# Where TensorE turns the feed-forward activations of the first two layers: after each row block's products, or both after the last one

## What was changed

For pieces 1 to 10 of both feed-forward blocks, the turns of row block 0 move from behind the fourth part of the down products to behind the eighth and last, directly ahead of the turns of row block 1. The transposes are the same and as many.

```diff
                             elif last and k == 1:
                                 ins.then_inc(summed.sem, 1)
-                            if j < n_it and d == dn - 1 and at % 4 == 3:
-                                a_turn(j, b)
+                            if j < n_it and d == dn - 1 and at == 7:
+                                a_turn(j, 0)
+                                a_turn(j, 1)
```

## What the kernel has to compute

```python
def swiglu(h, w_gate, w_up, w_down):
    return (jax.nn.silu(h @ w_gate) * (h @ w_up)) @ w_down

for i in range(DEPTH):                      # DEPTH = 2
    ...                                     # h = h + attention
    h = h + swiglu(rmsnorm(h, norm_ffn[i]), ffn_w_gate[i], ffn_w_up[i], ffn_w_down[i])
    gate = jax.nn.sigmoid(rmsnorm(h, norm_ple[i]) @ ple_w_gate[i])
    h = h + gate * (p[i] @ ple_w_proj[i])
```

## The kernel as it stood

| what | value |
| --- | --- |
| time, median of 3 runs | 996.93 us (996.74 to 998.97) |
| the profiled execution, its own time | 997.15 us |
| its span in the profile | 995.3 us |
| granted TensorE clock, mean | 0.998 of full speed |
| busy: TensorE (PE) | 984.1 us, 99% |
| busy: VectorE (DVE) | 644.9 us, 65% |
| busy: ScalarE (ACT) | 506.2 us, 51% |

### One profiled run, no edit

How to read it: one execution, slowest core, us unless ns; L and a number is a source line. 1 busy time by engine, 2 the same in 40 slices (tenths; PEclk the granted TensorE clock), 3 DMA queues, 4 the chain that set the end, 5 groups by cost and what they waited for, 6 DMA issues and landing times.

```text
span 995.3 us, 14663 instructions
## 1 busy us (share of the span) xinstructions
PE 984.1 (99%) x5874; PEld 858.4 (86%) x5874; DVE 644.9 (65%) x1015; ACT 506.2 (51%) x751; POOL 131.6 (13%) x207
## 2 busy tenths in 40 slices
PE   8999999999999999999999999999999999999997
PEld 8999788888888898888888888889889999999995
DVE  6878776555556887656755555578665967545554
ACT  7676654444445565645534344465654455344442
POOL 2300995900000000000000000013600000000000
PEclk9999999999999999999999999999999999999999
DMA  9954579856554574334755555545543338555511
GB/s 292 255 197 139 146 170 221 275 174 205 176 193 162 169 247 136 105 108 148 239 185 195 186 184 197 174 175 169 191 144 111 111 109 285 173 190 191 184 71 43
DMA packets 113668, 174.78 MB, mean 176 GB/s; under 512 B 6152, under 2 KB 74768, under 8 KB 113600
## 3 DMA queue, kind: packets, MB, share of 16 engines
q1 hardware_dynamic: 107168, 165.43, 52.0%
q0 software_dynamic: 6272, 8.15, 3.5%
q10 hardware_dynamic: 160, 0.27, 0.1%
HBM read 172.77 MB, written 1.05 MB: 175 GB/s over the span
## 4 chain that ended last, share of the span: by engine, by line
PE 95%; DVE 3%; ACT 1%; DMA 1%; issue 0%; SPq 0%
PE bank L1051 29%; PE bank L1052 28%; PE bank L1053 28%; PE bank L1173 2%; PE bank L1066 1%; PE bank L1203 1%; DVE wl L1591 1%; PE bank L1294 1%; PE bank L1233 1%; PE bank L1239 1%; PE bank L1227 1%; PE bank L1183 1%; DMA h<-in_x_dram 1%; PE bank L1206 0%; DVE v_reg L1644 0%
## 5 line engine op out<-in xcount | busy, mean ns | idle before, releaser
L1591 DVE TENSOR_TENSOR wl<-raw,wh 128x2048 fp32r<-128x2048 f32 x152 | 348.8, 2302 | 172.9 <-ACT wh L626 172.8
L626 ACT ACTIVATE wh<-raw 128x2048 fp32r<-128x2048 f32 x152 | 288.0, 1909 | 107.7 <-PE bank L1053 107.7
L1051 PE MATMUL bank<-wh,xh 128*128 128x512 f32 (+2 forms) x664 | 250.2, 377 | 0.0
L1052 PE MATMUL bank<-wl,xh 128*128 128x512 f32 (+2 forms) x664 | 245.3, 369 | 0.0
L1053 PE MATMUL bank<-wh,xl 128*128 128x512 f32 (+2 forms) x664 | 245.2, 369 | 0.0
L1051 PE MATMUL bank<-xh,wh 128*128 128x256 f32 (+1 forms) x672 | 194.8, 290 | 0.2
L1052 PE MATMUL bank<-xl,wh 128*128 128x256 f32 (+1 forms) x672 | 190.4, 283 | 0.0
L1053 PE MATMUL bank<-xh,wl 128*128 128x256 f32 (+1 forms) x672 | 190.4, 283 | 0.0
L1053 PEld LDWEIGHTS bank<-wh,xl 128*128 128x128 f32 (+1 forms) x664 | 124.4, 187 | 22.2
L1051 PEld LDWEIGHTS bank<-wh,xh 128*128 128x128 f32 (+1 forms) x664 | 124.4, 187 | 22.0 <-issue 1.4
L1052 PEld LDWEIGHTS bank<-wl,xh 128*128 128x128 f32 (+1 forms) x664 | 124.6, 188 | 20.2
(11 more groups left out here) (257 smaller groups left out, 880.3 us busy)
## 6 DMA issues: line engine op xcount, KB each, us to landing
raw<-in_w_ff_dram SPq DMA_DIRECT2D x32, 1024.0 KB, 5.3
raw<-in_ffn_w_gate_dram SPq DMA_DIRECT2D x44, 512.0 KB, 4.0
raw<-in_ffn_w_up_dram SPq DMA_DIRECT2D x44, 512.0 KB, 5.0
raw<-in_ffn_w_down_dram SPq DMA_DIRECT2D x22, 1024.0 KB, 5.0
raw<-in_na_w_qkv_dram SPq DMA_DIRECT2D x12, 1024.0 KB, 5.1
raw<-in_w_in_dram SPq DMA_DIRECT2D x12, 1024.0 KB, 5.2
raw<-in_da_w_qkv_dram SPq DMA_DIRECT2D x8, 1024.0 KB, 10.2
raw<-in_ple_w_gate_dram SPq DMA_DIRECT2D x8, 1024.0 KB, 5.0
```

The lines of the kernel that those rows point to most:

```text
L626: nc.scalar.activation(wh[:, i % RING, :], raw[:, i % RAW, :], ACT.Copy).then_inc(s_hi, 1)
L1051: nc.tensor.matmul(dst, lh, rh, start=start, stop=False, skip_group_check=True)
L1052: nc.tensor.matmul(dst, lh, rl, start=False, stop=False, skip_group_check=True)
L1591: nc.vector.tensor_tensor(wl[:, i % RING, :], raw[:, i % RAW, :], wh[:, i % RING, :].bitcast(F32), ALU.subtract).then_inc(s_lo, 1)
```

## On the chip

The edit hardly moved the run time (+0.15%).

With the change the kernel takes 998.39 us (median of 20 runs, 997.91 to 1000.41) against 996.89 us before (20 runs, 996.46 to 998.97): a ratio of 1.0015, with a 95% interval of 1.0009 to 1.0021. It is slower by about 1.5 us (0.9 to 2.1), which is within 0.3%.

A forecast was written before the change was run, and what follows sets the result against it. The prediction took TensorE to bound the kernel, busy 99% of the span. From 996.93 us it subtracted 0.4 for joined groups and added 1.8 for two new waits: 998.3 us, range 997.0 to 999.7.

The forecast's parts named there:

- TensorE bounds the blocks, so only its own stream counts: Feed-forward blocks: TensorE is busy 99% of the span, so only changes to its own stream count, unless a wait appears.
- Joining saves about 0.02 us a piece, 0.4 us in all: Ten pieces in each block: two groups of two transposes cost 0.50 us, one of four 0.48; 0.4 us saved.
- The last piece has no cover; a new wait near 0.9 us a block: Piece 10: row block 0's way 1.25 us, plus 0.1 restart, less 0.48 for the group; 1.8 us in both blocks.
- The strongest other way: End of each block: VectorE in a weight split, waits about 3.2 us, 1003 us; slower by over 0.3% got 0.09.
- The sum: Whole kernel: 996.93 less 0.4 saved plus 1.8 for new waits gives 998.3 us, within 0.3% (chance 0.87).

## Afterwards

### Why the prediction was right

The main cause: a feed-forward block is worked off in 11 pieces of its hidden columns. In each of the two blocks the last piece's down products follow its turns with no other work between, and with both turns behind the last product of the piece before, TensorE waits for row block 0's way through ScalarE (copy) and VectorE (low part): its next product starts 1.05 us late. With the turns of only that last piece joined, the kernel took 999.0 us and the two blocks 2.01 us more than before; with the last piece turned as before and pieces 1 to 9 joined, they took 0.37 us less. The two effects add up to +1.64 us, and the whole change shows +1.63 in its trace and +1.5 (0.9 to 2.1) in its time.

- *TensorE bounds the blocks, so only its own stream counts.* Held. Row block 0's later copies in pieces 1 to 9 cost nothing: with these pieces joined and the last one left alone, TensorE waited for no low part, and the ratio to the kernel before was 1.0000.
- *Joining saves about 0.02 us a piece, 0.4 us in all.* Held: 0.37 us over 18 joined groups, 0.021 each, which would be 0.41 over 20. The number came from piece 0, where the kernel before already turned both row blocks in one group; that it is small is what decided the sign of the sum.
- *The last piece has no cover; a new wait near 0.9 us a block.* The mechanism held, the size was a little short: 1.0 us a block. The way from the start of the turns to the end of the low part, 1.25 us as read from the trace before, was right (1.26 us with row block 0 turned one part, three products, ahead of row block 1). Off was the rest of the term: 0.1 us was allowed for the restart, a guess that no row stood for, and 0.48 us was subtracted for a group without a wait. The restart took 0.15 us (the product started 1.40 us after the turns). Of the 0.48 only 0.35 lies between the turns and the next product; the other 0.13 is the slower pace of the products behind a group, and that is paid behind a wait as well (nine products from the waiting one on took 2.16 us, against 2.04 at 0.227 each). So the delay is 1.40 - 0.35 = 1.05 us a block. The prediction also put row block 0's turns 2.97 us ahead of the first product that needs them; that is the distance to row block 1's turns, to the product it was 3.10 (642.83 to 645.93), and no term used it.
- *The strongest other way: VectorE caught in a 2.3 us weight split when the copy is done, 1003 us.* It did not happen: in the second block of the trace after, the split ahead ended at 644.89 us (642.60 plus 2.29), and VectorE then idled 1.47 us until the copy came.
- *The sum.* +1.4 forecast, +1.5 measured: 998.3 against 998.39 us. That it came within 0.1 us is partly luck. Unrounded, its terms give +1.34 (two waits of 0.87 less 0.4), against +1.63 in the trace; both errors of the wait made it too small, and the measured +1.5 has an interval of 0.9 to 2.1.

That the wait is the length of this one way, and not a cost of the joined group, is shown by turning row block 0 of the last piece one part, three products, ahead of row block 1, with pieces 1 to 9 joined: the time from its turns to the first product stayed at 1.41 us while the delay of that product fell from 1.05 to 0.36 us, and the two blocks then took 0.27 us more than before in place of 1.63.

With row block 0 turned that one part ahead, the low part ended at 645.38 us (644.96 plus 0.42), the weight load of the waiting product began at 645.50 and the product at 645.53. So 0.12 of the 0.15 us of the restart belong to no instruction in the trace. The Trainium skill, page Perfetto Trace Analysis, section Per-instruction lifecycle, says that waiting for a semaphore and its propagation lie outside the window that the profiler reports. The trace agrees in so far as nothing of TensorE was issued in those 0.12 us; what they consist of no run here shows.

### What to carry to other kernels

When a loop's steps are moved later because the next iteration gives them cover, look at the last iteration by itself: there the cover is missing, and two uncovered waits of 1 us outweighed twenty savings of 0.02. What a merged group saves is best read from a place where the kernel already has one; what a lost lead costs is the whole way from the producer's start to the consumer's next start, gaps between engines included, less the work left in between. Joining the pieces with cover alone keeps the saving, but at 0.4 us of 997 it is below what these runs can resolve.

One way to shorten the uncovered way was not tried. The kernel has TensorE wait for the low part ahead of the first product, but of each three products (`wh,ah`, `wl,ah`, `wh,al` on the timeline) only the third reads it. If the first two waited for ScalarE's copy alone, they could start about 0.4 us sooner, an estimate from the 0.42 us that VectorE takes for the low part.

### What the runs showed of the hardware beyond that

A pair of transposes more in a group costs nearly as much as a pair by itself: a group of two takes 0.25 us out of TensorE's stream, one of four 0.48 us, so breaking the stream one time fewer brought just 0.021 us. Only a part of that lies ahead of the next product, which starts 0.14 us behind the start of a group of two and 0.35 us behind that of a group of four; the rest is the slower pace of the products that follow.

The list of waits understated this wait. It counts from the modelled end of the transposes (0.60 us after their start), so a delay of 1.05 us reads as 0.81; and the delay of 0.36 us a block that was left with row block 0 turned one part ahead isn't listed at all (the page shows 0.2 us of idle time in both blocks together, with nothing named that ended it). The starts on the timeline are what to go by.
